# Weight units of a decoder block loaded two at a time, as 1 MB with rows of 8 KB

## The chip, the cores and the metric

The kernel runs on the 8 cores of one Trainium2 chip. Every core computes 64 of the 512 tokens and reads all the weights for itself; nothing is exchanged between cores. The metric is the device time of the slowest core in microseconds (us). The kernel before takes 979.88 us, the median of three runs (976.84 to 980.04).

## The reference

One decoder block in float32, on 512 tokens of 2048 features. In short:

```python
proj = rms_norm(x) @ w_in                       # 10800 columns: qa fa ia ga qb kc vc ks vs kw vw gates merge_a merge_b
ya = (norm(hgrn2(qa, fa, ia)) * silu(ga)) @ w_proj_a      # gated linear recurrence, 8 heads
yb = nsa(qb, kc, vc, ks, vs, kw, vw, gates) @ w_proj_b    # attention: compressed, selected, window
h  = x + rms_norm((sigmoid(merge_a) * ya + sigmoid(merge_b) * yb) @ w_out)
out = h + rms_norm((silu(rms_norm(h) @ w_gate) * (rms_norm(h) @ w_up)) @ w_down)   # 5632 hidden
```

## The kernel before, in words

**Units.** All large weights are cut into 512 units of 128 x 1024 float32, 512 KB each. The host lays them in one array `w` in the order in which they are used (`weight_stream`, the list `STREAM`), each unit contiguous, so that the row of one partition is 4 KB long and the 128 rows of a unit lie back to back. Only the units "X" (token-major x, eight of them) come from another array.

**Stages.** The stream begins with the projections of all tokens (rounds C, F0, F1, K, V), whose weights are split in a high and a low part by ScalarE and VectorE for three matmuls each, mixed with blocks that only the core's own 64 tokens need. Then come X and I (the recurrence's values) with the B projection's blocks `pb0` to `pb3` between them. From unit 200 on all units are used directly, once, for the own 64 tokens: the A projection `pa0` to `pa3` (16 units), `o0` to `o3` (32), the feed-forward's gate and up blocks `g0`, `u0` to `g10`, `u10` (176), and `d0` to `d3` (88): 312 units.

**Slots.** A unit lands in one of 40 slots of 4 KB a partition. The stream starts with a ring of 9 slots; when other buffers have had their last reader, their space is handed over to the ring (`handed_back`, lines 184 to 189), and six `passing` slots are used once. From unit 250 on, the ring has 34 slots: the unit that used a slot before is the one 34 places earlier. Slots with neighbouring numbers mostly lie side by side in the buffer memory, but not everywhere: slots 8 and 9, 18 and 19, 24, 25, 26, 33 and others have a gap or other space between them. Lines 375 to 394 walk through the stream and give each unit its slot (`slot_of`), the unit before it in that slot (`before`), and the count of loads on the slot's semaphore (`use_of`). Each slot has its own semaphore `landed[r]`.

**Order of the work.** One queue, SP's, issues all unit loads in the order of the stream (lines 428 to 448). Ahead of each load it waits until TensorE has done with the slot's previous unit (`wait_unit`, lines 400 to 404: line 402 and 404 are its waits), so a load goes out as soon as its own slot is free and the hardware queue takes it (line 437). TensorE waits for the landing of each unit ahead of its first matmul (`own_whole`, line 898, and `project`, line 642; all matmuls are recorded under line 508) and counts the unit as done after its last. The end of the kernel is the last `d3` unit, then the norm and the store of four pieces. The POOL queue issues a few small loads beside it, `x_own` (64 rows of 8 KB) among them.

Of the kernel before, what the change touches and what calls it, by code (L numbers as in the profile page):

```python
# [21 lines left out]
F32 = mybir.dt.float32  # L22
F32R = mybir.dt.float32r
# [3 lines left out]
ACT = mybir.ActivationFunctionType  # L27
# [3 lines left out]
P = 128  # L31
# [21 lines left out]
UNIT = 1024  # L53
SPLIT_RING = 3
SPLIT_AHEAD = 5
X_AHEAD = 10
RAW_BASE = 12 - SPLIT_RING
Z_AT = 129.8125
# [34 lines left out]
def weight_stream():  # L93
    stream, rest = [], []
    for name, own, between in ROUNDS:
        rest += [(b, q) for b in own for q in range(n_units(b))]
        for q in range(8):
            stream.append((name, q))
            stream += rest[:between[q]]
            rest = rest[between[q]:]  # L100
    assert not rest
    stream += [(b, q) for b in AFTER_ROUNDS for q in range(8)]
    for d in range(DT):
        if d % 2 == 0:
            stream.append(("X", d // 2))
        stream.append(("I", d))
        if d < 12:
            stream.append((FILLERS[d // 4], d % 4))
    order = FILLERS[3:] + LATE + [f"o{j}" for j in range(4)]
    for j in range(FB):  # L110
        order += [f"g{j}", f"u{j}"]
    order += [f"d{j}" for j in range(4)]
    for b in order:
        stream += [(b, q) for q in range(n_units(b))]
    return stream


STREAM = weight_stream()
AT = {s: u for u, s in enumerate(STREAM)}
# [43 lines left out]
X_FREE = ("V", 7)  # L163
HEADS_FREE, Y_FREE = ("X", 0), ("I", 15)
FIRST_PASSING = ("pa2", 2)
# [3 lines left out]
    0, 128, 256, 384, 832, 864, 896, 904, 912, 944, 976, 980)  # L169


def hybrid_block(nc, w, x_t, x_tok, x_own, w_gate, vecs, consts, mask, rope_k, pe, w2, b2, g_post, g_postf, out):
    with ExitStack() as ctx:
        def sem(name):
            return ctx.enter_context(nc.semaphore(name))
# [3 lines left out]
        def at(name, shape, dt, kb):  # L179
            return nc.alloc_sbuf_tensor_at(name, shape, dt, offset=base + int(kb * KB))  # L180


        slot_at = [4 * (SPLIT_RING + r) for r in range(RAW_BASE)]
        handed_back = {}
        for reader, places in ((X_FREE, [48 + 4 * r for r in range(16)]),
                               (HEADS_FREE, [121] + [Z_AT + kb for kb in (44, 48, 68, 72)]),
                               (Y_FREE, [0, 4, 8, 112])):
            handed_back[AT[reader]] = list(range(len(slot_at), len(slot_at) + len(places)))
            slot_at += places

        passing = [len(slot_at) + n for n in range(6)]
        slot_at += [Z_AT + kb for kb in (28, 32, 36, 40, 52, 56)]

        raw = [at(f"w_raw{r}", [P, UNIT], F32, kb) for r, kb in enumerate(slot_at)]

        low = [at(f"w_lo{r}", [P, UNIT], F32R, kb) for r, kb in enumerate(slot_at)]
        whi = [at(f"w_hi{r}", [P, UNIT], F32R, 4 * r) for r in range(SPLIT_RING)]
        XH = at("x_hi", [P, DT, T], F32R, 48)
        XL = at("x_lo", [P, DT, T], F32R, 80)
# [127 lines left out]
        vec_in, con_in, cmp_in, kd_kcs_in = (sem(n) for n in ("vec_in", "con_in", "cmp_in", "kd_then_kcs_in"))  # L327

        small_loads = [(s, 1) for s in x_in] + [(wg_in, 1), (mask_in_s, 1), (vec_in, 1), (con_in, 1)]
        landed = [sem(f"unit_landed{r}") for r in range(RAW_BASE)] + [s for s, loads in small_loads]  # L330
        landed += [sem(f"unit_landed{r}") for r in range(len(landed), len(slot_at))]
        hi_ready, lo_ready, unit_done, bank_done = sem("hi_ready"), sem("lo_ready"), sem("unit_done"), sem("bank_done")
# [39 lines left out]
        block = ctx.enter_context(nc.Block())  # L372


        slot_of, before, use_of = [], [], []
        last, uses = {}, {RAW_BASE + n: loads for n, (s, loads) in enumerate(small_loads)}
        ring = list(range(RAW_BASE))


        freed_by = {r: reader for reader, slots in handed_back.items() for r in slots}  # L380
        freed_by.update({r: AT[HEADS_FREE] for r in passing})
        for u in range(len(STREAM)):
            for reader in [v for v in handed_back if v <= last.get(ring[0], -1)]:
                ring = handed_back.pop(reader) + ring
            if 0 <= u - AT[FIRST_PASSING] < len(passing):
                r = passing[u - AT[FIRST_PASSING]]
            else:
                r = ring.pop(0)
                ring.append(r)
            slot_of.append(r)  # L390
            before.append(last.get(r))
            uses[r] = uses.get(r, 0) + 1
            use_of.append(uses[r])
            last[r] = u

        def wait_split(engine, u):

            engine.wait_ge(lo_ready, SPLIT_NO[u] + 1)

        def wait_unit(engine, u):  # L400

            engine.wait_ge(unit_done, u + 1)
            if DIRECT[u]:
                engine.wait_ge(even_done, DIRECT_NO[u] + 1)
# [20 lines left out]

        @block.sync
        def _(sp):
            def load(u):
                r = slot_of[u]
                if before[u] is not None:  # L430

                    wait_unit(sp, before[u])
                elif r >= RAW_BASE:

                    wait_unit(sp, freed_by[r])
                name, q = STREAM[u]
                sp.dma_start(raw[r][:], x_tok[q] if name == "X" else w[u]).then_inc(landed[r], 16)  # L437

            sp.dma_start(vec[:], vecs).then_inc(vec_in, 16)
            for u, (name, q) in enumerate(STREAM):  # L440
                if u < 8:
                    sp.dma_start(XS[:, 2 * u:2 * u + 2, :], x_t[2 * u:2 * u + 2].rearrange("k p t -> p k t")).then_inc(x_in[u], 16)
                load(u)
                if u == 8:
                    sp.dma_start(con[:], consts).then_inc(con_in, 16)
                    sp.dma_start(wgf[:], w_gate).then_inc(wg_in, 16)
                if (name, q) == ("C", 7):
                    sp.dma_start(mask_in[:], mask).then_inc(mask_in_s, 16)
            for c in range(4):
                sp.wait_ge(y_ready, c + 1)  # L450
                sp.dma_start(out[:, c * T:(c + 1) * T], Y[:, c * T:(c + 1) * T]).then_inc(stored, 16)
            sp.wait_ge(stored, 64)
# [53 lines left out]
        def _(pe_):  # L506
# [132 lines left out]

            def project(u, d):  # L640

                pe_.wait_ge(landed[slot_of[u]], 16 * use_of[u])
                pe_.wait_ge(yf_ready, d + 1)
                for hp in range(4):
                    for half in range(2):
                        h = 2 * hp + half
                        done = mm(ps[OWN * half:OWN * half + OWN, 2, hp * P:(hp + 1) * P], YF[d % 2][:, h * OWN:(h + 1) * OWN],
                                  raw[slot_of[u]][:, h * P:(h + 1) * P], d == 0 and hp == 0, d == DT - 1)
                        if hp == 3:
                            done.then_inc((even_done, unit_done)[half], 1)  # L650
# [244 lines left out]
            def own_whole(u, name, q, tokens, bank, last_q):  # L895

                side(name, q, 0)
                pe_.wait_ge(landed[slot_of[u]], 16 * use_of[u])
                for j in range(2):
                    done = mm(ps[OWN * j:OWN * (j + 1), bank, :], tokens[:, 2 * q + j, :],  # L900
                              raw[slot_of[u]][:, j * T:(j + 1) * T], q == 0, q == last_q)
                    done.then_inc((even_done, unit_done)[j], 1)
# [22 lines left out]
            for u, (name, q) in enumerate(STREAM):  # L925
                if name in ROUND_NAMES:
                    all_tokens(u, name, q)
                elif name in OWN_BLOCKS:
                    n = OWN_BLOCKS.index(name)
# [26 lines left out]
                elif name in LATE:  # L956
                    n = LATE.index(name)
# [51 lines left out]
        def _(act):  # L1009
            act_fn = nc.scalar.activation  # L1010
# [5 lines left out]
            def split_hi(n):  # L1016
                u = SPLIT_UNITS[n]
                r = slot_of[u]
                if n >= SPLIT_RING:

                    act.wait_ge(unit_done, SPLIT_UNITS[n - SPLIT_RING] + 1)
                act.wait_ge(landed[r], 16 * use_of[u])
                act_fn(whi[n % SPLIT_RING][:], raw[r][:], ACT.Copy).then_inc(hi_ready, 1)  # L1023

            def round_x(g):
                act.wait_ge(x_in[g], 16)
# [340 lines left out]
        def _(dve):  # L1367
            tt, ts, stt = nc.vector.tensor_tensor, nc.vector.tensor_scalar, nc.vector.scalar_tensor_tensor
            MUL, ADD, SUB, MAX = ALU.mult, ALU.add, ALU.subtract, ALU.max
# [5 lines left out]
            def split_lo(n):  # L1375
                r, p = slot_of[SPLIT_UNITS[n]], n % SPLIT_RING
                dve.wait_ge(hi_ready, n + 1)
                tt(low[r][:], raw[r][:], whi[p][:].bitcast(F32), SUB).then_inc(lo_ready, 1)  # L1378

            def rest_x(g):  # L1380
                for k in (2 * g, 2 * g + 1):
# [404 lines left out]
            for c in range(4):  # L1786
                v = Y[:, c * T:(c + 1) * T]
# [112 lines left out]
```

## Time and profile before

| | before |
|---|---|
| median of three runs | 979.88 us |
| profiled execution: its own time | 974.38 us |
| span of its slowest core (core 3; all: 963.9 to 972.6) | 972.6 us |
| TensorE matmuls busy | 863.9 us (89%) |
| VectorE, ScalarE, GpSimd busy | 254.4, 204.8, 28.9 us |
| DMA: moved, mean rate | 277.34 MB, 285 GB/s |

The span, cut in 40 equal slices of 24.3 us, shows where the work lies. Digits are busy tenths of a slice, PEclk is the TensorE clock granted in tenths, DMA the busy share of the core's 16 DMA engines:

```profile
PE   8999999999999999999998999997777777776675
PEld 7766775656666665466663343322221122211110
DVE  5657343323446543451123020000000000000001
PEclk8999999999999998999999999999999999999999
DMA  8957557878776458949999999999999999999995
GB/s 259 324 163 240 190 177 227 299 272 283 274 267 205 165 193 271 336 152 293 338 326 334 325 339 327 332 332 327 330 331 329 335 335 329 338 326 336 331 325 191
```

### The profile page before, as it was taken

To read this page: it belongs to the slowest core of one execution; us is meant where nothing else is said; L and a number is where in the kernel's file an instruction comes from. 1 tells how busy PE (TensorE), PEld (TensorE's weight loads), DVE (VectorE), ACT (ScalarE), POOL (GpSimd) and SP (SyncE) were. 2 spreads that over 40 slices of the span, in tenths; PEclk is the share of its full clock that TensorE was granted. 3 is DMA by queue.
4 is the path that set the end of the run, shared out by engine and by line. 5 is a ranking of instruction groups with operands and counts; after the bars stand their busy time and mean duration, and the time that the engine had idled before them with its cause. 6 is when DMAs were issued, how large, how long until landed. Compare 5 with 4: busy or idle time off the path is not lost.

```text
span 972.6 us, 11196 instructions; the slowest of 8 cores (963.9 to 972.6 us)
## 1 busy us (share of the span) xinstructions
PE 863.9 (89%) x4411; PEld 437.6 (45%) x4411; DVE 254.4 (26%) x434; ACT 204.8 (21%) x325; POOL 28.9 (3%) x29
## 2 busy tenths in 40 slices
PE   8999999999999999999998999997777777776675
PEld 7766775656666665466663343322221122211110
DVE  5657343323446543451123020000000000000001
ACT  3624342113142233454220221010000001000000
POOL 5400000000000000000000000000000000000000
PEclk8999999999999998999999999999999999999999
DMA  8957557878776458949999999999999999999995
GB/s 259 324 163 240 190 177 227 299 272 283 274 267 205 165 193 271 336 152 293 338 326 334 325 339 327 332 332 327 330 331 329 335 335 329 338 326 336 331 325 191
DMA packets 77571, 277.34 MB, mean 285 GB/s; under 512 B 8768, under 2 KB 8816, under 8 KB 77456
## 3 DMA queue, kind: packets, MB, share of 16 engines
q1 hardware_dynamic: 76800, 274.38, 84.6%
q0 software_dynamic: 720, 2.26, 0.9%
q8 instruction: 35, 0.57, 0.3%
q14 instruction: 16, 0.13, 0.0%
HBM read 275.03 MB, written 0.52 MB: 283 GB/s over the span
## 4 chain that ended last, share of the span: by engine, by line
PE 50%; DMA 31%; DVE 1%; ACT 1%; issue 1%; DVEq 0%; SPq 0%; ACTq 0%
PE ps L508 49%; DMA w_raw<-in_w 31%; PE ps L561 1%; DVEq L1373 0%; DVE y L1788 0%; DVE own_out L1742 0%; ACT own_out L1293 0%; ACT own_out L1060 0%; SPq L437 0%; DVE merge_gates_first L1744 0%; ACT junk L1169 0%; ACT w_hi L1023 0%; PE ps L740 0%; DVE h L1709 0%; DVE merge_gates_second L1754 0%
## 5 line engine op out<-in xcount | busy, mean ns | idle before, releaser
L508 PE MATMUL ps<-w_raw,h_gained 128*64 128x512 f32 x704 | 181.2, 623 | 43.3 <-DMA w_raw<-in_w 42.1
L508 PE MATMUL ps<-w_raw,hidden 128*64 128x512 f32 x352 | 96.8, 626 | 39.0 <-DMA w_raw<-in_w 38.6
L508 PEld LDWEIGHTS ps<-w_raw,h_gained 128*64 128x64 f32 x704 | 41.4, 138 | 164.8 <-DMA w_raw<-in_w 106.4
L1378 DVE TENSOR_TENSOR w_lo<-w_raw,w_hi 128x1024 fp32r<-128x1024 f32 x56 | 71.8, 1285 | 152.2 <-ACT w_hi L1023 151.9
L508 PE MATMUL ps<-w_raw,own_x 128*64 128x512 f32 x448 | 109.6, 613 | 0.0
L508 PE MATMUL ps<-x_hi,w_hi 128*128 128x512 f32 x256 | 104.5, 414 | 3.6 <-ACT w_hi L1023 3.3
L508 PE MATMUL ps<-x_lo,w_hi 128*128 128x512 f32 x256 | 100.0, 396 | 0.0
L508 PE MATMUL ps<-x_hi,w_lo 128*128 128x512 f32 x256 | 98.7, 390 | 0.0
L1023 ACT ACTIVATE w_hi<-w_raw 128x1024 fp32r<-128x1024 f32 x56 | 59.4, 1060 | 145.4 <-DMA w_raw<-in_w 124.8
L508 PEld LDWEIGHTS ps<-w_raw,hidden 128*64 128x64 f32 x352 | 19.0, 136 | 114.2 <-DMA w_raw<-in_w 93.1
L1725 DVE TENSOR_SCALAR up_out<-ps,rstd_h 128x512 f32<-128x512 f32 x11 | 8.3, 751 | 208.1 <-PE ps L508 208.1
L508 PEld LDWEIGHTS ps<-x_hi,w_hi 128*128 128x128 f32 x256 | 49.0, 192 | 30.1 <-issue 15.1
L508 PEld LDWEIGHTS ps<-x_lo,w_hi 128*128 128x128 f32 x256 | 49.1, 192 | 9.3
L508 PEld LDWEIGHTS ps<-x_hi,w_lo 128*128 128x128 f32 x256 | 48.1, 188 | 10.5
L508 PEld LDWEIGHTS ps<-w_raw,own_x 128*64 128x64 f32 x448 | 27.6, 137 | 50.1 <-issue 49.8
L1332 ACT ACTIVATE own_out<-ps,rstd_h 128x512 f32<-128x512 f32 x11 | 7.6, 689 | 175.7 <-PE ps L508 175.7
L508 PE MATMUL ps<-w_raw,merged 128*64 128x512 f32 x128 | 31.3, 597 | 0.0
L1350 ACT ACTIVATE own_out<-ps 128x512 f32<-128x512 f32 x4 | 2.4, 598 | 129.0 <-PE ps L508 129.0
L1766 DVE TENSOR_TENSOR y<-ps,g_postf 64x512 f32<-64x512 f32 x4 | 2.7, 683 | 102.4 <-ACT junk L1169 102.4
L508 PE MATMUL ps<-w_hi,x_hi 128*128 128x512 f32 x64 | 27.0, 422 | 0.0
L508 PE MATMUL ps<-att_hi,w_hi 128*128 128x512 f32 x64 | 26.8, 419 | 0.0
L508 PE MATMUL ps<-att_hi,w_lo 128*128 128x512 f32 x64 | 25.2, 393 | 0.0
(293 smaller groups left out, 862.2 us busy)
## 6 DMA issues: line engine op xcount, KB each, us to landing
w_raw<-in_w SPq DMA_DIRECT2D x504, 512.0 KB, 17.8
x_in<-in_x_t SPq DMA_DIRECT2D x8, 512.0 KB, 14.2
w_raw<-in_x_tok SPq DMA_DIRECT2D x8, 512.0 KB, 12.4
cmp_in_k<-cmp_in_k POOLq DMA_DIRECT2D x2, 256.0 KB, 4.2
cmp_in_v<-cmp_in_v POOLq DMA_DIRECT2D x2, 256.0 KB, 5.6
rope_k<-in_rope_k POOLq DMA_DIRECT2D x1, 512.0 KB, 4.7
x_own<-in_x_own POOLq DMA_DIRECT2D x1, 512.0 KB, 8.8
out<-y SPq DMA_DIRECT2D x4, 128.0 KB, 2.3
```

The costliest lines, as they stand in the source:

```text
L508: return nc.tensor.matmul(o, l, r, start=start, stop=stop, skip_group_check=True)
L561: o = nc.tensor.transpose(ps[:, 5, c * P:(c + 1) * P], PB[k % 3][:, c * P:(c + 1) * P], ident)
L1023: act_fn(whi[n % SPLIT_RING][:], raw[r][:], ACT.Copy).then_inc(hi_ready, 1)
L1332: act_fn(og[j % 2][:], ps[:, 4 * (j % 2), :], ACT.Identity, scale=rh[:]).then_inc(gate_out, 1)
L1350: act_fn(ob[j % 2][:], ps[:, j % 2, :], ACT.Copy).then_inc(d_out, 1)
L1378: tt(low[r][:], raw[r][:], whi[p][:].bitcast(F32), SUB).then_inc(lo_ready, 1)
L1725: ts(ou[j % 2][:], ps[:, 4 * (j % 2) + 1, :], rh[:], None, MUL).then_inc(up_out, 1)
L1766: tt(Y[:, j * T:(j + 1) * T], ps[0:OWN, 2 + j % 2, :], GPF[:, j * T:(j + 1) * T], MUL).then_inc(d_gained, 1)
```

## The change

From the first unit of `pa0` (unit 200) to the third-last of the stream, a unit whose slot lies right behind the slot of the unit before it is no longer loaded by itself: the two go in one load of 1 MB, if the first isn't already the second of another pair. The host stores such two units interleaved, so that each partition's row is 8 KB, one unit's 4 KB behind the other's. The plan moves ahead of the kernel function (`plan_slots`) and gives for each unit the slot whose semaphore counts its landing (`lands`). The slots of one run of neighbouring places become slices of one tensor. A pair waits for both of its slots, then issues one load; both units' readers wait on the first slot's semaphore.

```diff
+        if FIRST_TWO < u <= LAST_TWO and r and slot_at[r] == slot_at[r - 1] + 4 and lands[u - 1] == slot_of[u - 1] == r - 1:
+
+            lands.append(r - 1)
+            use_of.append(use_of[u - 1])
+        else:
+            uses[r] = uses.get(r, 0) + 1
+            lands.append(r)
+            use_of.append(uses[r])
+        last[r] = u
...
+def with_next(u):
+    return u + 1 < len(STREAM) and LANDS[u + 1] == SLOT_OF[u] != SLOT_OF[u + 1]
...
+                    two[r + n] = rows[:, n * UNIT:(n + 2) * UNIT]
...
             def load(u):
                 r = slot_of[u]
-                if before[u] is not None:
-
-                    wait_unit(sp, before[u])
-                elif r >= RAW_BASE:
-
-                    wait_unit(sp, freed_by[r])
+                if lands[u] != r:
+                    return
+                wait_free(u)
+                if with_next(u):
+                    wait_free(u + 1)
+                    both = w[u:u + 2].rearrange("u p f -> (u p f)").rearrange("(p f) -> p f", p=P)
+                    sp.dma_start(two[r], both).then_inc(landed[r], 16)
+                    return
...
-                pe_.wait_ge(landed[slot_of[u]], 16 * use_of[u])
+                pe_.wait_ge(landed[lands[u]], 16 * use_of[u])
...
+    for u in range(len(STREAM)):
+        if with_next(u):
+            stream[u:u + 2] = np.concatenate([stream[u], stream[u + 1]], axis=1).reshape(2, P, UNIT)
```

`FIRST_TWO` is unit 200 and `LAST_TWO` unit 509 of 0 to 511. Matmuls, their order and all other engines' work are unchanged.

## Rows read from the trace of the kernel before

**Rows 1.** The page's chain that ended last, shares of the span by engine

```profile
PE 50%; DMA 31%; DVE 1%; ACT 1%; issue 1%; DVEq 0%; SPq 0%; ACTq 0%
```

**Rows 2.** That chain in order of time, from 640 us: start us, us, what

```profile
639.38 7.04 PE ps L508 x29
646.43 18.98 DMA w_raw<-in_w
665.45 0.75 PE ps L508 x3
...
945.56 17.00 DMA w_raw<-in_w
962.61 1.13 PE ps L508 x4
```

**Rows 3.** Stretches of core 3: us, each engine's busy us, then PEclk, DMA share, GB/s

```profile
447.00:500.00 53.00, 53.00 (x359) 35.90 (x356) 10.28 (x11) 19.36 (x25) 0.00 (x0) 1.00 1.01 330
500.00:560.00 60.00, 54.83 (x264) 21.96 (x266) 12.60 (x23) 10.13 (x26) 1.54 (x3) 0.97 1.00 330
560.00:640.00 80.00, 78.78 (x372) 31.61 (x370) 9.49 (x20) 13.88 (x30) 0.00 (x0) 0.97 1.00 331
640.00:957.00 317.00, 235.64 (x946) 59.87 (x942) 11.43 (x19) 13.39 (x27) 0.00 (x0) 0.99 1.00 332
```

**Rows 4.** Stretches of cores 0 and 1, early, late and at the end

```profile
core 0: us, PE busy (x) PEld busy (x) DVE busy (x) ACT busy (x) POOL busy (x), PEclk, DMA share, GB/s
8.00:28.00 20.00, 18.34 (x77) 13.64 (x78) 14.41 (x12) 7.91 (x10) 15.35 (x9) 1.00 0.99 322
30.00:44.00 14.00, 14.00 (x60) 9.78 (x59) 10.91 (x11) 10.95 (x15) 5.64 (x4) 1.00 1.00 316
600.00:900.00 300.00, 234.38 (x974) 64.72 (x972) 13.08 (x22) 16.06 (x30) 0.00 (x0) 0.99 1.00 332
952.00:956.00 4.00, 2.98 (x13) 0.59 (x10) 0.00 (x0) 0.60 (x1) 0.00 (x0) 1.00 0.06 26
...
core 1: us, PE busy (x) PEld busy (x) DVE busy (x) ACT busy (x) POOL busy (x), PEclk, DMA share, GB/s
8.00:28.00 20.00, 18.01 (x72) 14.57 (x72) 14.41 (x11) 8.60 (x11) 14.93 (x8) 0.91 1.02 321
30.00:44.00 14.00, 14.00 (x60) 9.76 (x59) 10.90 (x11) 11.11 (x15) 5.63 (x4) 1.00 1.00 324
600.00:900.00 300.00, 233.33 (x970) 64.18 (x966) 13.09 (x22) 16.73 (x32) 0.00 (x0) 0.99 1.00 332
952.00:956.00 4.00, 2.99 (x12) 0.59 (x12) 0.00 (x0) 0.00 (x0) 0.00 (x0) 1.00 1.03 420
```

**Rows 5.** Packets of core 3 in 700:800 and 520:540; the page's issue row of `x_in`

```profile
DMA packets 9084, 33.11 MB, mean 331 GB/s; under 512 B 1009, under 2 KB 1009, under 8 KB 9081
...
DMA packets 1739, 6.46 MB, mean 323 GB/s; under 512 B 214, under 2 KB 230, under 8 KB 1674
...
x_in<-in_x_t SPq DMA_DIRECT2D x8, 512.0 KB, 14.2
```

**Rows 6.** SP's waits in 440:560; landings in 380:420; issues and landings in 460:480 and 700:800

```profile
SPq L404 <- PE ps L508: 56.4, 46, 6.2
...
DMA to landing us min/median/max: 3.3/15.4/19.1
...
L437 SPq DMA_DIRECT2D w_raw<-in_w x16: 327/446/773, 462.1 to 477.9; - x16
DMA to landing us min/median/max: 7.4/10.2/17.3
...
L437 SPq DMA_DIRECT2D w_raw<-in_w x63: 383/1302/3852, 698.8 to 799.1; - x63
DMA to landing us min/median/max: 17.8/19.1/21.4
```

**Rows 7.** TensorE: gate and up group; `w_raw`'s matmuls in 940:972; waits in 760:900

```profile
L508 PE MATMUL ps<-w_raw,h_gained 128*64 128x512 f32 x704 | 181.2, 623 | 43.3 <-DMA w_raw<-in_w 42.1
...
L508 PE MATMUL ps<-w_raw,hidden x64: 592/618/643, 939.8 to 963.1; 128*64 128x512 f32 x64
...
PE ps L508 <- DMA w_raw<-in_w: 37.0, 65, 2.3
```

More of the change, by code:

```diff
@@ L169, with plan_slots @@
     0, 128, 256, 384, 832, 864, 896, 904, 912, 944, 976, 980)
+SMALL_LOADS = 12
+FIRST_TWO, LAST_TWO = AT["pa0", 0], len(STREAM) - 3
+def plan_slots():
+    slot_at = [4 * (SPLIT_RING + r) for r in range(RAW_BASE)]
+    handed_back = {}
+    for reader, places in ((X_FREE, [48 + 4 * r for r in range(16)]),
+                           (HEADS_FREE, [121] + [Z_AT + kb for kb in (44, 48, 68, 72)]),
+                           (Y_FREE, [0, 4, 8, 112])):
+        handed_back[AT[reader]] = list(range(len(slot_at), len(slot_at) + len(places)))
+        slot_at += places
+    passing = [len(slot_at) + n for n in range(6)]
+    slot_at += [Z_AT + kb for kb in (28, 32, 36, 40, 52, 56)]
+    slot_of, before, use_of, lands = [], [], [], []
+    last, uses = {}, {RAW_BASE + n: 1 for n in range(SMALL_LOADS)}
+    ring = list(range(RAW_BASE))
+    freed_by = {r: reader for reader, slots in handed_back.items() for r in slots}
+    freed_by.update({r: AT[HEADS_FREE] for r in passing})
+    for u in range(len(STREAM)):
+        for reader in [v for v in handed_back if v <= last.get(ring[0], -1)]:
+            ring = handed_back.pop(reader) + ring
+        if 0 <= u - AT[FIRST_PASSING] < len(passing):
+            r = passing[u - AT[FIRST_PASSING]]
+        else:
+            r = ring.pop(0)
+            ring.append(r)
+        slot_of.append(r)
+        before.append(last.get(r))
+        if FIRST_TWO < u <= LAST_TWO and r and slot_at[r] == slot_at[r - 1] + 4 and lands[u - 1] == slot_of[u - 1] == r - 1:
+            lands.append(r - 1)
+            use_of.append(use_of[u - 1])
+        else:
+            uses[r] = uses.get(r, 0) + 1
+            lands.append(r)
+            use_of.append(uses[r])
+        last[r] = u
+    return slot_at, slot_of, before, use_of, lands, freed_by
+SLOT_AT, SLOT_OF, BEFORE, USE_OF, LANDS, FREED_BY = plan_slots()
+def with_next(u):
+    return u + 1 < len(STREAM) and LANDS[u + 1] == SLOT_OF[u] != SLOT_OF[u + 1]
 def hybrid_block(nc, w, x_t, x_tok, x_own, w_gate, vecs, consts, mask, rope_k, pe, w2, b2, g_post, g_postf, out):
@@ L180, in at @@
             return nc.alloc_sbuf_tensor_at(name, shape, dt, offset=base + int(kb * KB))
[L183 to L196, printed above, removed]
+        slot_at, slot_of, before, use_of, lands, freed_by = SLOT_AT, SLOT_OF, BEFORE, USE_OF, LANDS, FREED_BY
+        raw, low, two = [], [], {}
+        for r, kb in enumerate(slot_at):
+            if r and kb == slot_at[r - 1] + 4:
+                continue
+            count = next(n for n in range(1, len(slot_at) + 1) if slot_at[r + n:r + n + 1] != [kb + 4 * n])
+            rows = at(f"w_raw{r}", [P, count * UNIT], F32, kb)
+            rests = at(f"w_lo{r}", [P, count * UNIT], F32R, kb)
+            for n in range(count):
+                raw.append(rows[:, n * UNIT:(n + 1) * UNIT])
+                low.append(rests[:, n * UNIT:(n + 1) * UNIT])
+                if n + 1 < count:
+                    two[r + n] = rows[:, n * UNIT:(n + 2) * UNIT]
         whi = [at(f"w_hi{r}", [P, UNIT], F32R, 4 * r) for r in range(SPLIT_RING)]
@@ L329, in hybrid_block @@
         small_loads = [(s, 1) for s in x_in] + [(wg_in, 1), (mask_in_s, 1), (vec_in, 1), (con_in, 1)]
+        assert len(small_loads) == SMALL_LOADS
         landed = [sem(f"unit_landed{r}") for r in range(RAW_BASE)] + [s for s, loads in small_loads]
@@ L372, in hybrid_block @@
         block = ctx.enter_context(nc.Block())
[L375 to L394, printed above, removed]
         def wait_split(engine, u):
@@ L427, in _, with wait_free @@
         def _(sp):
-            def load(u):
+            def wait_free(u):
                 r = slot_of[u]
@@ L435, in load @@
                     wait_unit(sp, freed_by[r])
+            def load(u):
+                r = slot_of[u]
+                if lands[u] != r:
[6 more added lines that the diff above has]
+                    return
                 name, q = STREAM[u]
-                sp.dma_start(raw[r][:], x_tok[q] if name == "X" else w[u]).then_inc(landed[r], 16)
+                sp.dma_start(raw[r], x_tok[q] if name == "X" else w[u]).then_inc(landed[r], 16)
             sp.dma_start(vec[:], vecs).then_inc(vec_in, 16)
@@ L897, in own_whole @@
                 side(name, q, 0)
-                pe_.wait_ge(landed[slot_of[u]], 16 * use_of[u])
+                pe_.wait_ge(landed[lands[u]], 16 * use_of[u])
                 for j in range(2):
@@ L1022, in split_hi @@
                 act.wait_ge(landed[r], 16 * use_of[u])
-                act_fn(whi[n % SPLIT_RING][:], raw[r][:], ACT.Copy).then_inc(hi_ready, 1)
+                act_fn(whi[n % SPLIT_RING][:], raw[r], ACT.Copy).then_inc(hi_ready, 1)
             def round_x(g):
@@ L1377, in split_lo @@
                 dve.wait_ge(hi_ready, n + 1)
-                tt(low[r][:], raw[r][:], whi[p][:].bitcast(F32), SUB).then_inc(lo_ready, 1)
+                tt(low[r], raw[r], whi[p][:].bitcast(F32), SUB).then_inc(lo_ready, 1)
             def rest_x(g):
@@ L1866 @@
             stream[u] = wide[name][2 * P * q:2 * P * (q + 1)].reshape(2, P, 512).transpose(1, 0, 2).reshape(P, UNIT)
+    for u in range(len(STREAM)):
+        if with_next(u):
+            stream[u:u + 2] = np.concatenate([stream[u], stream[u + 1]], axis=1).reshape(2, P, UNIT)
     x = a["x"][0]
```

## The prediction, made before the changed kernel had run

> **What bounds the kernel now.** I read the chain of waits first. Followed back from the last instruction it is 50% TensorE and 31% landing of `w_raw` [rows 1]. The two follow each other: until 646 us the chain is TensorE, and from there to 962.6 us it is one landing after another, with a piece of TensorE of a few us between them [rows 2]. The table of stretches says what the DMA did meanwhile: from 447 us to 957 us its engines are busy all the time (share 1.00 to 1.01) and move 330 to 332 GB/s in every stretch, also in those where TensorE is still the later of the two (53.00 of 53 us, 78.78 of 80 us) [rows 3]. TensorE eats stock there that was loaded ahead; at 646 us the stock is gone, and in 640 to 957 us it works 235.6 of 317 us. So everything behind about 447 us ends when the bytes have come: the end is set by the rate of the loads, and TensorE has about 80 us of slack behind 640 us.
>
> What holds the rate at 332 GB/s? At the end of the run one sees it. Cores 0 and 1 both get 332 GB/s in 600 to 900 us. In 952 to 956 us core 0 has finished (26 GB/s), and core 1, with the same loads of 512 KB and rows of 4 KB, moves 420 GB/s [rows 4]. The 16 DMA engines of a core can thus do 420 GB/s with these very rows and load sizes. While both cores of a pair load, what binds is something that they share, at 664 GB/s for the two. One unit of 512 KB (524,288 bytes) costs 1.579 us shared and 1.248 us alone.
>
> **The parts of the change.** I applied the rule of the diff to the slot list by hand. Of the 312 units from pa0 on, 254 come in 127 pairs and 58 stay single, because a neighbour slot is missing or the last two units are left out. Bytes are the same; 312 loads become 185; a row in memory and in the buffer grows from 4 KB to 8 KB for 254/312 = 81% of the bytes. Their time now is 254 x 1.579 = 401 us. A change of the shared rate by 1% is worth 4.0 us.
>
> *Half as many transfers, half as many rows.* A window of 100 us holds 9084 packets, 1009 of them under 512 B: that is 63 loads x 16 engines of closing markers and 8075 rows of 4 KB [rows 5]. In 520 to 540 us, when `x_own` with its 64 rows of 8 KB comes, 1739 - 1674 = 65 packets are of 8 KB and more: an 8 KB row is one packet here. So packets in this stage nearly halve. Is a packet a cost? Alone the engines are 27% faster with the same packets, so this work fits in the time for which each engine waits on the shared limit. The trace also has rows of 2 KB: in 8 to 28 us the loads of `x_in` (eight of 512 KB, rows of 2 KB, issued by turns with units, [rows 5]) are about half of the bytes, and the pair moves 322 + 321 = 643 GB/s; in 30 to 44 us, nearly all rows of 3 to 4 KB, it moves 316 + 324 = 640 GB/s [rows 4]. Twice the rows for half of the bytes cost nothing that one sees. Both stages are 3% under the later 664, with or without short rows. I take 0 for this edit. The bounds: for a gain, that the shared limit vanished altogether, (1.579 - 1.248) x 254 = 84 us, of which TensorE's slack lets through about 80; for a loss, the lowest of these rates with share 1.00, 316 GB/s or 1.659 us a unit, +20 us. Near these zeros stand the two ends that I carry on: the 3% between 643 and 664 (1.631 against 1.579 us a unit), read as a price of rows or as something that a pattern can lose: 0.052 us a unit either way, 13 us.
>
> The trace shows 332 GB/s a core with both loading. The Trainium skill's page "HBM Reference" (section Access) puts each core's share at about 358 GB/s when both stream, and "DMA: Bandwidth & Descriptors" (Rules for kernel authors) wants at least 1 MiB a DMA for the most bandwidth. By these two a pair that reached 358 would cost 1.464 us a unit, and 29 us would go. The trace agrees with the shared limit and not with its size; no row here shows a load of 1 MB.
>
> *The wait for two slots.* A pair is issued when the second slot is free, so the first unit goes later, at the time of the second. Where it could matter is 468 to 560 us: there the queue waits for TensorE (46 waits, 56.4 us, the longest 6.2 us) and a load lands a median 10.2 us after its issue, at the least 7.4 us [rows 6]. Late, in 700 to 800 us, a landing takes 19.1 us, 12 units' time, and an issue itself 1302 ns: the queue is full, slots have long been free, and the ring of 34 units leaves room even with 12 loads of 1 MB under way. For the DMA to run dry, the added wait (one unit of TensorE, 1 to 3 us) must be longer than the stock under way: 7.4 us less the 3.3 us that a load takes at the least [rows 6] is 4.1 us. Taken: 0; bounds 0 and 3 us (one dry spell of the longest added wait). The issues themselves get fewer, and SP isn't what anything waits for.
>
> *The first unit of a pair lands with the second.* TensorE starts it 1.58 us later. In the DMA-bound stage that is idle time moved, not added: two units bring 2 x 1.03 us of work (181.2 us over 176 units, [rows 7]) in 3.16 us. Only at the end does it count: u 508 and 509 come together, then 510 and 511 singly. The last load lands at 962.56 us and TensorE needs 1.13 us more [rows 2]. Of the slow core the last units come at the lone rate, 1.25 us apart, hardly more than a unit of TensorE (two by two matmuls of 618 ns [rows 7], 1.24 us), so TensorE keeps up to a unit of arrears: +1.0 us, between 0 and 1.3. The wait on the clock: TensorE's gaps grow from 0.5 to about 1.1 us; it has now gaps of up to 2.3 us in 760 to 900 us [rows 7] at a granted clock of 0.99 [rows 3, 4], the upper of its two levels. Nothing taken. Until 468 us nothing changes.
>
> **The sum.** 0 (rows and transfers) + 0 (slots) + 1.0 (end) = +1.0 us on the profiled execution's 974.4 us (span 972.6 and 1.8 around it): 975.4. That execution lies 5.5 us under the median of the three timed runs, 979.9. On that: 980.9, and since one of the three is at 976.8 I say 980.
>
> **Rivals.** *B, rows or transfers do cost in the shared state.* If all of the 3% in 8 to 28 us were the price of 2 KB rows, units all of such rows would cost 0.104 us more for 8 more rows an engine, 13 ns a row; 4 rows fewer a unit give 0.052 x 254 = -13 us: 968, its own range 951 to 976. For it: the queue is never empty, so any saving on the bytes' path goes straight to the end, and TensorE has room. Against: 30 to 44 us is as slow without the short rows, and the lone core shows spare speed. The skill's rule above would make this case 951.
>
> *C, longer rows are served worse by what the two cores share.* Each engine then works on regions twice as far from its neighbours', and each turn holds the path for twice as long. Place: 468 us to the end; price, at the 643 GB/s that the pair has also shown at share 1.00: +13 us, 994; own range 984 to 1001. It decides from a loss of 1.2% on (4.9 us of 401). For it: the pair's rate isn't one number, 640 to 664 [rows 4]; in 520 to 540 us, with the only 8 KB rows, core 3 has 323 GB/s [rows 5], 3% low. Against: that is one window, and the rows of a load lie back to back in memory in either kernel.
>
> *D, the loads are not what they say*, long rows being cut to 4 KB: 980. Against: the 65 long packets. *E, the slot waits run the DMA dry* for some 3 us in 468 to 560 us: 983.
>
> **Chances.** Forecast A 0.42, B 0.35, C 0.17, D 0.04, E 0.02. Bound for "no change" is 0.5%, 4.9 us, about what can be measured here. Faster: nearly all of B and 0.02 of A, 0.36. Slower: nearly all of C, 0.02 of A, half of E, 0.19. Within: 0.45. A's own range is 975 to 985. The range has to take most of B and half of C: 966 to 988 leaves about 0.10 out on each side.
>
> **What would show it.** Packets in a window of 100 us fall from 9084 to about 5400; the stretches of 600 to 900 us still read 331 to 333 GB/s a core at share 1.00 (A), over 340 (B), under 328 (C). In 468 to 560 us the share stays at 1.00; a share under 0.98 would be E. Landing rises from 19 us towards 30, as 12 loads now are more bytes. The last `w_raw` landing to the end of TensorE grows from 1.13 to some 2 us. The forecast is wrong if the rate moves by over 1.2%, and the lone core's rate at the end (420 before) tells whether the engines or the shared part moved.

## The result, and the profile after

The changed kernel takes 970.16 us, the median of four runs (969.3 to 972.53), beside 978.74 us for the kernel before (976.84 to 980.04). The ratio is 0.9916 with a 95% interval of 0.9898 to 0.9933: faster by 8 us, 0.8%. The forecast was "no change", 980 us; the time lies in the stated range, but on the side of rival B. The two profiled executions show less than the timed runs: 972.53 us (span 970.7, core 1) against 974.38, which lies below all four timed runs of the kernel before. So the question is also whether the 8 us are real; the same kernel run again in two later groups of runs, on two chips, gave 0.994 and 0.992 (below). In some executions the cores of one die show a lower clock and take some per cent longer: these are left out of all ratios here, which leaves three executions of e3 and two each of e5 and e7, and where the trace is of such an execution (e3) cores 0 to 3, the die that was not so disturbed, are read.

The stretches of core 1 of the changed kernel (us, each engine's busy us, then PEclk, DMA share, GB/s), to be laid beside [rows 3]:

```profile
447.00:500.00 53.00, 53.00 (x352) 35.96 (x348) 10.29 (x11) 18.68 (x24) 0.00 (x0) 1.00 1.00 329
500.00:560.00 60.00, 54.84 (x250) 21.06 (x250) 12.10 (x23) 10.09 (x26) 1.54 (x3) 0.91 1.00 329
560.00:640.00 80.00, 78.79 (x377) 31.74 (x374) 9.99 (x21) 12.71 (x28) 0.00 (x0) 0.98 1.00 335
640.00:950.00 310.00, 221.94 (x936) 68.98 (x934) 11.42 (x19) 14.48 (x28) 0.00 (x0) 0.96 1.00 335
600.00:900.00 300.00, 228.14 (x990) 74.55 (x987) 12.40 (x21) 16.42 (x30) 0.00 (x0) 0.97 1.00 336
```

The DMA is as busy as before, and what it moves on this core has gone from 331 or 332 to 335 or 336 GB/s once the pairs are the bulk of it (334 to 336 over the eight cores in 600 to 900 us). No new idle time of the DMA has come in up to 950 us.

The page's issue rows (engine, count, KB each, median us to landing), then the packets and SP's 1 MB issues (ns, least, median, most) and landings in 700 to 800 us, to be laid beside [rows 5] and [rows 6]:

```profile
w_raw<-in_w SPq DMA_DIRECT2D x127, 1024.0 KB, 27.8
w_raw<-in_w SPq DMA_DIRECT2D x250, 512.0 KB, 8.1
...
DMA packets 5479, 33.65 MB, mean 336 GB/s; under 512 B 607, under 2 KB 607, under 8 KB 2141
...
L477 SPq DMA_DIRECT2D w_raw<-in_w x27: 354/2516/6427, 697.4 to 796.5; - x27
DMA to landing us min/median/max: 25.2/29.7/35.2
```

There are the 127 loads of 1 MB. Of 5479 packets 3338 are of 8 KB; before there were 9084 for about the same bytes. A landing takes 29.7 us in place of 19.1.

The last two pieces of the chain of waits that carry the units, beside the last two of [rows 2]:

```profile
933.38 24.79 DMA w_raw<-in_w
958.21 3.70 PE ps L551 x16
```

TensorE does 16 matmuls, four units, without a wait behind this landing; before it had four matmuls and 1.13 us. But this landing is not the last one. It is the last pair's, and two single units are still under way. These are their issues (the first and last start, then the time to landing), and TensorE's weight load for the last unit, which waited for that unit:

```profile
L480 SPq DMA_DIRECT2D w_raw<-in_w x2: 2672/2701/2730, 936.2 to 939.0; - x2
DMA to landing us min/median/max: 21.7/22.4/23.2
...
960.71 0.27 PEld L551 LDWEIGHTS ps<-w_raw,hidden 128*64 128x64 f32 x4 [0.58 <-DMA w_raw<-in_w]
```

The last unit was issued at 939.0 and landed 21.7 us later, at 960.7; TensorE ended its 3.70 us at 961.9, 1.2 us behind that. So the last landing came 1.9 us earlier than on the slowest core before (960.7 against 962.56), and next to nothing was lost behind it.

Something else costs at the end. A load has landed when the last of the 16 DMA engines has done its part (16 closing markers a load [rows 5]), and the engines do not end together. These are the 8 us ahead of the last landing, on core 3 before and on core 1 after:

```profile
954.50:962.50 8.00, 6.80 (x26) 1.19 (x24) 0.00 (x0) 0.00 (x0) 0.00 (x0) 1.00 0.62 255
952.60:960.60 8.00, 6.48 (x32) 1.66 (x26) 0.00 (x0) 0.00 (x0) 0.00 (x0) 1.00 0.33 135
```

The engines are busy 0.62 of this time before and 0.33 after (over the eight cores 0.62 to 0.78, and 0.31 to 0.64). By these two lines 2.3 us more of an engine's time are idle, which takes back a part of what the higher rate gave in this execution. Why the engines end further apart, no run here shows.

### The profile page after: what moved, and what is told of

It is laid out like the page before. It is cut to its first block, busy times and chain, and to the rows that moved or that the text cites. A ratio compares the mean times of both kernels' runs of the same rounds, so it can differ in the third digit from the quotient of the medians.

```text
span 970.7 us, 11072 instructions; the slowest of 8 cores (964.1 to 970.7 us)
## 1 busy us (share of the span) xinstructions
PE 852.7 (88%) x4411; PEld 447.6 (46%) x4411; DVE 254.1 (26%) x434; ACT 204.2 (21%) x325; POOL 28.9 (3%) x29
## 4 chain that ended last, share of the span: by engine, by line
PE 49%; DMA 32%; DVE 1%; ACT 1%; issue 1%; DVEq 0%; SPq 0%; ACTq 0%
PE ps L551 48%; DMA w_raw<-in_w 32%; PE ps L604 1%; DVEq L1416 0%; ACT w_hi L1066 0%; DVE y L1831 0%; DVE own_out L1785 0%; ACT own_out L1336 0%; ACT own_out L1103 0%; SPq L480 0%; DVE merge_gates_first L1787 0%; DVE w_lo L1421 0%; ACT junk L1212 0%; PE ps L783 0%; DVE h L1752 0%
## 5 line engine op out<-in xcount | busy, mean ns | idle before, releaser
L551 PE MATMUL ps<-w_raw,h_gained 128*64 128x512 f32 x704 | 174.5, 628 | 48.3 <-DMA w_raw<-in_w 48.1
L551 PE MATMUL ps<-w_raw,hidden 128*64 128x512 f32 x352 | 90.3, 624 | 42.9 <-DMA w_raw<-in_w 42.6
L551 PEld LDWEIGHTS ps<-w_raw,h_gained 128*64 128x64 f32 x704 | 46.4, 141 | 157.0 <-DMA w_raw<-in_w 81.1
L551 PEld LDWEIGHTS ps<-w_raw,hidden 128*64 128x64 f32 x352 | 23.3, 140 | 106.8 <-DMA w_raw<-in_w 70.1
L551 PE MATMUL ps<-w_raw,merged 128*64 128x512 f32 x128 | 33.7, 638 | 0.0
```

Source lines behind the costliest of these rows:

```text
L551: return nc.tensor.matmul(o, l, r, start=start, stop=stop, skip_group_check=True)
```

## The experiments

Theories at the start: R, the 8 KB rows lift the shared rate; N, fewer and larger transfers (or more bytes under way) do. What these runs measured, against the kernel before in the same group of runs:

| run | load, row | ratio (95%) | GB/s a core in 600 to 900 us |
|---|---|---|---|
| e0, the changed kernel | 1 MB, 8 KB | 0.994 (0.9917 to 0.9963) | 339 or 340 |
| e1 | 1 MB, 4 KB | 1.0012 (0.9996 to 1.0028) | 333 or 334 |
| e2, last 14 units single | 1 MB, 8 KB | 0.9935 (0.991 to 0.9959) | 339 or 340 |
| e3, up to four units | 2 MB, 16 KB | 0.9931 (0.9899 to 0.9964) | 341 or 342 |
| e4, the kernel before | 512 KB, 4 KB | 968.5 against 970.3 us, one execution | 332 to 334 |
| e5 | 512 KB, 2 KB | 991.5 and 993.0 against 970.3 us: 1.023 | 317 to 320 |
| e6 | 512 KB, 4 KB every 8 KB | 1.0067 (1.0052 to 1.0082) | 332 to 334 |
| e7 | 512 KB, 8 KB, 64 partitions | 1.2273 (1.2205 to 1.2341) | 238 to 255 |
| f0, the changed kernel | 1 MB, 8 KB | 0.9922 (0.9902 to 0.9943) | 337 or 338 |
| f1, fours in the middle | up to 2 MB, 16 KB | 0.992 (0.9896 to 0.9943) | 339 to 341 |
| f2, as e2 | 1 MB, 8 KB | 0.9914 (0.9897 to 0.993) | 337 or 338 |

e0 to e3 ran on one chip, e4 to e7 on a second, f0 to f2 on a third; compare within a group, since the changed kernel's own rate differs between the groups (first profile 335, e0 340, f0 338 GB/s) by as much as the edit gives.

**e0, the changed kernel again.** No edit.

> The changed kernel once more, unedited, as the reference for the others of this call: ratio to the kernel before 0.992 (0.990 to 0.993 measured first), a shared rate of 335 GB/s a core in 600 to 900 us against 332, and 3.7 us from the last landing to the end of TensorE's unit work against 1.13. If the gain of 8 us was the luck of one chip, the ratio comes out at 0.997 to 1.000, which is what the profiled executions alone (972.5 against 974.4) would give.

0.994: the gain is real, 5.8 us here (3.6 to 8.1). The rate is 339 or 340 GB/s on all eight cores.

**e1, 1 MB loads with 4 KB rows.** This splits R from N.

```diff
-                    both = w[u:u + 2].rearrange("u p f -> (u p f)").rearrange("(p f) -> p f", p=P)
-                    sp.dma_start(two[r], both).then_inc(landed[r], 16)
+                    both = w[u:u + 2].rearrange("u p f -> p u f")
+                    sp.dma_start(two[r].rearrange("p (u f) -> p u f", u=2), both).then_inc(landed[r], 16)
```

> The same 127 loads of 1 MB, but each unit stored as before, so that a load has 256 rows of 4 KB. Theory R (the 8 KB row is what lifts the shared rate): the rate falls back to 332 GB/s and the time to that of before or slightly above, since the late landing of a pair's first unit stays: ratio 0.998 to 1.003. Theory N (fewer and larger transfers, or more bytes under way, lift it): the rate stays at 335 and the ratio at 0.992.

Core 1 of e0, in 600 to 900 us, and the packets of its slowest core in 700 to 800 us:

```profile
600.00:900.00 300.00, 230.14 (x994) 74.53 (x992) 13.08 (x22) 16.44 (x31) 0.00 (x0) 0.96 1.00 340
...
DMA packets 5556, 34.19 MB, mean 342 GB/s; under 512 B 617, under 2 KB 617, under 8 KB 2153
```

The same of e1:

```profile
600.00:900.00 300.00, 230.48 (x969) 75.33 (x967) 13.08 (x22) 16.44 (x31) 0.00 (x0) 0.94 0.99 334
...
DMA packets 8738, 33.35 MB, mean 333 GB/s; under 512 B 604, under 2 KB 604, under 8 KB 8735
```

Both have the same number of loads (604 and 617 closing markers, where the kernel before had 1009) and about the same bytes under way. What differs is 8134 rows of 4 KB against 3403 of 8 KB and 1536 of 4 KB, and with it the rate. N falls: half the transfers alone are worth nothing that this run shows (1.0012), and R stands. From e1 to e0 the time falls by 7.0 us. The Trainium skill, page "DMA: Bandwidth & Descriptors", section Rules for kernel authors, asks for at least 1 MiB a DMA; in this kernel, whose queue is never empty, the run shows no gain from that by itself.

**e2, the last 14 units single.**

```diff
-FIRST_TWO, LAST_TWO = AT["pa0", 0], len(STREAM) - 3
+FIRST_TWO, LAST_TWO = AT["pa0", 0], len(STREAM) - 15
```

> The changed kernel with the pairs ending 12 units earlier: the last 14 units are loaded singly. At the end of the changed kernel TensorE has four units left when the last load lands (16 matmuls, 3.70 us). If it is the last pair that lands behind the singles that follow it, the 3.70 us go back to about 1.1 and the kernel gains 2 to 3 us on the changed one (ratio 0.989). If the last units come late for another reason, the 3.7 us stay and the time is that of the changed kernel.

The last pieces of core 1's chain in e2:

```profile
929.79 18.34 DMA w_raw<-in_w
948.17 1.13 PE ps L551 x4
```

All eight cores are back at 1.13 us in the chain. But the kernel gained only 0.5 us on e0, not 2 to 3, well inside both intervals. The expectation took the pair's landing for the last one: the pair lands ahead of the two singles, so the 3.70 us behind it ran beside their landings. f2 repeats it below.

**e3, up to four units in a load.** The rule of the pairs with four in place of two (`r - lands[u - 1] < 4`), the host storing up to four units interleaved.

> Up to four neighbouring units in one load: 2 MB with rows of 16 KB. Theory R, rows cost in proportion to their number: the step from 8 to 16 KB gives half of the step from 4 to 8, the rate goes from 335 to about 336.5 and the ratio from 0.992 to 0.990, less what a later end takes (the last group's first unit waits for four). Theory S (the gain is one of the step to 8 KB alone, or of 1 MB): rate 335, time that of the changed kernel or 1 to 3 us worse at the end.

Core 1 of e3: 447 to 500 us, 600 to 900 us, and the end of its chain:

```profile
447.00:500.00 53.00, 53.00 (x360) 36.26 (x361) 10.28 (x11) 16.44 (x23) 0.00 (x0) 1.00 0.96 312
600.00:900.00 300.00, 236.97 (x990) 83.57 (x988) 13.07 (x22) 17.13 (x32) 0.00 (x0) 0.90 1.00 341
...
889.52 45.92 DMA w_raw<-in_w
935.48 15.48 PE ps L557 x56
```

The rate rises again, by less: 1048 rows an engine behind unit 200 against 1480 with pairs and 2496 before. The other side is seen too. In 447 to 500 us the share is 0.96 here and 0.93 to 0.96 on cores 0 to 3, where the kernel before has 0.99 to 1.01: the wait for up to four slots lets the DMA run dry for 2 to 4 us, rival E. The long last piece, 14 units in 15.48 us, is not lost time either. The last two units on this core:

```profile
L486 SPq DMA_DIRECT2D w_raw<-in_w x2: 1691/1981/2271, 918.6 to 920.4; - x2
DMA to landing us min/median/max: 29.4/29.6/29.9
```

The last one landed at 949.8, and TensorE ended at 951.0, again 1.2 us behind it. The time is that of the pairs.

**e4, the kernel before, for its profile on the second chip.** No edit.

> The kernel before, unedited, for its profile on this chip: the shared rate of its 512 KB loads with 4 KB rows in 600 to 900 us. The 1 MB loads with 4 KB rows had 334 GB/s a core. If the number of transfers is worth nothing, this reads 334 as well; if it is worth something, less, and then the row length is not all of the 340 that 8 KB rows had.

**e5, rows of 2 KB.** Edit of the kernel before; the host stores the two halves of each unit one behind the other.

```diff
+                if u >= AT["pa0", 0]:
+                    halves_of = w[u].rearrange("p f -> (p f)").rearrange("(h p f) -> p h f", h=2, p=P)
+                    sp.dma_start(raw[r][:].rearrange("p (h f) -> p h f", h=2), halves_of).then_inc(landed[r], 16)
+                    return
```

> The kernel before with every unit from pa0 on stored as two halves, so that each 512 KB load has 256 rows of 2 KB. If each row has a price in the shared state (4 to 8 KB gave 1.8%, that is 28 ns a unit for 4 rows fewer an engine, 7 ns a row), 8 rows more cost 56 ns a unit of 1.57 us: the rate falls from 334 to about 322 GB/s, and the time grows by 312 x 0.056 = 17 us, ratio 1.018. If the early stage with its 2 KB rows told the truth (643 against 640 GB/s a pair), nothing changes: 334, ratio 1.00.

Core 0 of e4, in the shared state and where it loads alone:

```profile
600.00:900.00 300.00, 239.01 (x988) 66.13 (x982) 13.09 (x22) 17.13 (x32) 0.00 (x0) 0.98 1.00 333
948.00:952.00 4.00, 3.30 (x14) 0.59 (x12) 0.00 (x0) 0.00 (x0) 0.00 (x0) 1.00 1.02 415
```

The same of e5:

```profile
600.00:900.00 300.00, 223.74 (x922) 60.54 (x918) 12.40 (x21) 14.78 (x27) 0.00 (x0) 0.99 1.01 319
970.00:974.00 4.00, 3.04 (x12) 0.59 (x12) 0.00 (x0) 0.00 (x0) 0.00 (x0) 1.00 1.05 402
```

This is the plainest of the runs: 22 us slower by 2496 rows an engine more, 8.8 ns a row. From the rates (333 and 319) the same comes out: 1.574 against 1.644 us a unit, 0.07 us for 8 rows, 8.7 ns. That the two halves of a unit lie 256 KB apart in memory is an unlikely cause: e1's two units lie 512 KB apart and have the rate of whole units.

From 4 to 8 KB the price is less certain. The rates of e1 and e0 (334 and 340) give 1.570 against 1.542 us a unit for 4 rows fewer in 81% of the units: 0.028 over 3.26, 8.6 ns. The rates of the first two profiles (332, and 334 to 336) give 3 to 6 ns. The times give 6.9 ns from e1 to e0 (7.0 us over 1016 rows an engine), and 8.4, 5.7 and 7.5 ns for the changed kernel against the kernel before in the three groups (8.6, 5.8 and 7.6 us). So it is a price of the same size; that it is the same number is not shown, as the intervals of these times are about 2 us wide to either side.

The price is there for a core that loads alone as well, where a unit with 2 KB rows takes 1.304 us and one with 4 KB rows 1.248 us [rows 4] to 1.263: 5 to 7 ns a row, from stretches of 4 us only, in whose first half the other core of the pair still moved some 50 GB/s.

**e6, 4 KB rows one every 8 KB.** Pairs stored as in the changed kernel, each unit loaded by itself (`SECONDS` lists the second units of pairs), on its own slot's semaphore.

```diff
+                if with_next(u) or u in SECONDS:
+                    v = u - (u in SECONDS)
+                    both = w[v:v + 2].rearrange("u p f -> (u p f)").rearrange("(p f) -> p f", p=P)
+                    sp.dma_start(raw[r], both[:, (u - v) * UNIT:(u - v + 1) * UNIT]).then_inc(landed[r], 16)
+                    return
```

> Pairs stored interleaved as in the changed kernel, but each unit loaded by itself as 128 rows of 4 KB, one every 8 KB. If it is the places in memory on which the engines work at a time (twice as far apart with 8 KB rows) that lift the rate, this has the 340 GB/s and a ratio of 0.99. If it is the row itself, the length of one packet, it stays at 334 and 1.00.

Core 0 of e6:

```profile
600.00:900.00 300.00, 236.65 (x968) 67.59 (x965) 12.40 (x21) 16.44 (x30) 0.00 (x0) 0.96 1.00 333
```

The rate is that of the kernel before. The places in memory alone give nothing; the kernel even loses 0.7%, some 6.5 us. A part of this lies at the end, where the engines end far apart. The 8 us ahead of the last landing, on core 0 of e4 and on core 0 of e6:

```profile
947.90:955.90 8.00, 6.64 (x26) 1.19 (x24) 0.00 (x0) 0.00 (x0) 0.00 (x0) 1.00 0.69 279
954.20:962.20 8.00, 6.94 (x28) 1.19 (x24) 0.00 (x0) 0.00 (x0) 0.00 (x0) 1.00 0.36 148
```

That is 2.6 us of an engine's time (over the cores 0.25 to 0.42 here against 0.49 to 0.81). Another 1.5 us are in 447 to 560 us, where the cores' mean rate is 327 against 332 GB/s. The rest is open.

**e7, 8 KB rows in loads of 64 partitions.** The semaphore's count is raised for the second load, which the lines shown leave out.

```diff
-                    sp.dma_start(two[r], both).then_inc(landed[r], 16)
+                    for h in range(2):
+                        sp.dma_start(two[r][64 * h:64 * h + 64], both[64 * h:64 * h + 64]).then_inc(landed[r], 16)
```

> Rows of 8 KB without loads of 1 MB: each pair is loaded as two loads of 64 partitions, 512 KB each. If the row alone lifts the rate, this has 340 GB/s and a ratio of 0.994. If the number of transfers counts beside it, the rate lies between 334 and 340. If 64 partitions at a time are slower for a reason of their own, it falls below 334 and tells nothing on the rows.

Core 0 of e7:

```profile
600.00:900.00 300.00, 200.23 (x706) 60.56 (x704) 10.55 (x18) 10.94 (x20) 0.00 (x0) 0.83 1.02 255
```

The third case of its expectation: with 64 partitions at a time a quarter of the rate is gone, and of rows it tells nothing. So that 8 KB rows do their work in 512 KB loads is not shown; e1 and e5 are what stands for the row.

**f0, the changed kernel on the third chip.** No edit.

> The changed kernel again as the reference of this call: 1016 rows an engine fewer than before. With 2 KB rows 2496 rows an engine more cost 22 us, 8.8 ns a row; by that price -8.9 us, and +2.6 us for the late end: -6.3 us, ratio 0.9935.

0.9922, the forecast of 0.9935 within its interval.

**f1, a try at a better kernel.** As e3, with this limit for the units in a load:

```diff
+TOGETHER = lambda u: 2 if u < AT["g0", 0] else 4 if u < 458 else 2 if u < 498 else 1
```

> A try at a better kernel: pairs up to the feed-forward, then up to four units a load, from unit 458 on pairs again and the last 14 units singly. 1208 rows an engine, 1288 fewer than before. At 8.8 ns a row -11.3 us with the end of before (1.13 us): ratio 0.988. If what the 2 MB loads did to the end and to TensorE (lower granted clock, up to 15 us of stock unworked when the last group lands) comes from the fours in the middle and not from those at the end, the ratio stays at 0.993 or worse.

Core 1 of f1 in 560 to 640 us, then core 3, its slowest, in 560 to 640 and 600 to 700 us and the end of its chain:

```profile
560.00:640.00 80.00, 78.03 (x378) 31.57 (x375) 9.49 (x20) 13.77 (x30) 0.00 (x0) 0.98 1.00 341
...
560.00:640.00 80.00, 79.17 (x327) 32.24 (x325) 9.09 (x19) 11.63 (x27) 0.00 (x0) 0.80 0.99 326
600.00:700.00 100.00, 100.00 (x414) 36.02 (x412) 5.86 (x10) 7.72 (x14) 0.00 (x0) 0.85 1.00 339
...
937.90 17.67 DMA w_raw<-in_w
955.61 1.13 PE ps L557 x4
```

The end is in order on all cores (1.13 us) and the rate is 339 to 341 GB/s, and the ratio is still 0.992, not 0.988. The dry spell of e3 isn't there (pairs stand in that stage). In this execution a part of the missing gain shows on cores 2 and 3. Their granted clock is 0.80 in 560 to 640 us, so TensorE gives slots back later, a load of four units waits for four of them, and less is under way (on core 3 a load lands a median 17.0 us after its issue, on core 1 32.3 us): there they move 327 and 326 GB/s where cores 0 and 1 move 344 and 341 at 0.96 and 0.98. That is 3.5 us of bytes on core 3, and it and core 2 end last (964.1 and 965.6 us, the other cores 955.4 to 961.6). Pairs at the same clock of 0.80, cores 0 and 1 of f0, still had 336. Whether this is why 272 to 304 fewer rows an engine than in f0 and f2 bring nothing in the other executions of f1 isn't shown.

**f2, pairs with the last 14 units single, beside f0.** The edit of e2.

> Pairs with the last 14 units single, once more, beside the changed kernel on the same chip. 1512 rows an engine, 984 fewer than before: -8.7 us at 8.8 ns, and the end of before: ratio 0.991, 2.3 us ahead of the changed kernel. If it is again only 0.5 us ahead, the 3.7 us at the end are not wholly lost time.

0.9914 against 0.9922 for f0, 0.8 us, inside both intervals. The landings say why it isn't 2.6. The last pieces of core 3's chain in f0, and its last two units:

```profile
925.12 25.50 DMA w_raw<-in_w
950.66 3.71 PE ps L551 x16
...
L480 SPq DMA_DIRECT2D w_raw<-in_w x2: 2850/2871/2892, 927.7 to 930.7; - x2
DMA to landing us min/median/max: 22.4/23.3/24.1
```

and the last pieces in f2:

```profile
936.74 17.38 DMA w_raw<-in_w
954.17 1.13 PE ps L551 x4
```

In f0 the last unit landed at 953.1 and TensorE ended at 954.4, 1.2 us later; in f2 the last unit landed at 954.1 and TensorE needed 1.13 us more. So pairs at the end cost about 0.1 us behind the last landing, and there were no 2.6 us to have back. No version beats the changed kernel beyond the interval.

## Why the prediction was wrong

**What bounds the kernel: right.** The DMA's share is 1.00 from 447 us to the end in both, and a changed rate went to the end.

**"I take 0 for this edit": the step that failed.** By e5's price it should have been 254 units x 4 rows x 8.7 ns = 8.8 us, against a measured -8.6 us between the medians. (That these agree so well is in part luck: the two later groups gave 5.8 and 7.6 us.) Two readings led to the zero. The first was that the lone core's 420 GB/s show the engines' own work to lie hidden in the wait on the shared limit. That does not follow: e5 shows a row's price of 8.7 ns in the shared state and of 5 to 7 ns alone. In both states the price comes on top of what the bytes take; it is not covered by it. The second was the pair of early stretches in [rows 4]. Their packets, which I had not counted (core 0, 8 to 28 us, then 30 to 44 us):

```profile
DMA packets 2575, 6.44 MB, mean 322 GB/s; under 512 B 224, under 2 KB 224, under 8 KB 2574
...
DMA packets 1308, 4.43 MB, mean 316 GB/s; under 512 B 147, under 2 KB 147, under 8 KB 1308
```

2351 rows for 6.44 MB are 779 more than at 4 KB (1572), 49 an engine: by 8.7 ns 0.4 us of the 20, 2%. The four figures of [rows 4] that I compared differ among themselves by 2.5% (316 to 324), and in another execution of the same kernel core 0 has 310 in the second stretch. A comparison that could have shown 2% at best, between stretches that scatter by as much, was read as zero, where 1.2% of the rate decided between the cases.

**Rival B: right in its mechanism.** It had 13 ns a row and 968 us; the runs say 8.8 ns from 2 to 4 KB and 6 to 8 from 4 to 8 KB by the times, and the time is 970.2. Of its two causes, rows or transfers, it is the rows (e1). That its number came so near is partly luck: it put the whole 3% of the early stretch down to rows, which by 8.7 ns explain 2% of it, and 30 to 44 us is as slow with hardly a row too many (1161 for 4.43 MB, 80 more than at 4 KB).

**The 29 us by the Trainium skill's figures** (about 358 GB/s a core with both streaming, page "HBM Reference", section Specifications (TRN2), where the prediction names another section) did not come: the traces stay at 334 to 340, with 16 KB rows at 342.

**Rival C: refuted,** the rate rose with the row wherever two lengths were compared, from 2 to 16 KB. **D: refuted** by the 3338 packets of 8 KB. **E: hardly with pairs** (share 1.00 in 447 to 560 us on core 1 above, 0.97 to 1.00 over the cores of e0, at most some 1 us more idle than before), but with fours (0.93 to 0.96).

**Waits for two slots: 0, right within about 1 us. The end: +1.0,** where the runs show +0.1 (1.2 us from the last landing to the end of TensorE's units, against 1.13). The prediction took 1.24 us for a unit of TensorE; behind the pair's landing four of them took 3.70 us, 0.92 each, which is faster than the units land. What it did not have is that the 16 engines end further apart, some 2 us in the first profile. **Landing** "towards 30 us": 29.7. **Packets** "about 5400": 5479. The sign by which I wanted to tell A from B, 331 to 333 against over 340 GB/s, left out the 335 and 336 that came: the 1.2% from which it decides is 336. The other sign, the lone core's rate at the end, has not moved, but could not say much, as only four of the last ten units come in pairs. Core 5 of e0, with the other core of its pair nearly done, against 420 before:

```profile
941.00:945.00 4.00, 2.49 (x10) 0.40 (x8) 0.00 (x0) 0.00 (x0) 0.00 (x0) 1.00 1.01 419
```

Two things in the text ahead of the prediction need a word. Slots 8 and 9, and 18 and 19, do lie side by side in the buffer; what keeps them from being a pair is that the ring does not use them one behind the other. And 58 units stay single for either of these reasons. The count of 127 pairs is right.

## What to carry to other kernels

When the DMA queue is never empty and the end waits for bytes, count the rows each engine moves and give each its price: here some 6 to 9 ns, about 0.5% of a 512 KB unit's 1.575 us for each of the 8 rows that an engine has in it. Making rows longer (the host's layout decides) paid, making loads larger with the same rows did not. Don't gather so many units that the wait for free slots lets the queue run dry; from 8 KB on the runs showed no further gain. And look up the last landing itself: the chain of waits may stop at an earlier one.

## What the runs showed of the hardware that I had not expected

- A row costs 8.8 ns an engine beside its bytes from 2 to 4 KB, and 6 to 8 ns by the times from 4 to 8 KB, also while two cores share a limit. Whether it is spent in the DMA engine or in the memory isn't settled: only the length was changed, and the spacing (e6) ruled out as the source of the gain.
- A load of 64 partitions with 8 KB rows ran at 238 to 255 GB/s, at a DMA share of 1.02, where 128 partitions have 340.
- The 16 DMA engines of a core do not end together: in the last 8 us they were busy 0.62 to 0.78 of the time in the kernel before, 0.31 to 0.64 with pairs (0.45 to 0.82 in e0), and 0.25 to 0.42 with 4 KB rows one every 8 KB (e6).
- TensorE's granted clock was lower with the larger loads in the executions shown, in 600 to 900 us on cores 0 to 3: 0.98 or 0.99 in the kernel before, 0.96 or 0.97 with pairs, and 0.90 or 0.91 with fours. But it also varies by core and execution for the same kernel (0.90 and 0.91 on two cores of e4), so this is no more than seen together. Where the loads bound the kernel it cost no time that these runs could tell; with fours and 0.80 in 560 to 640 us it did (f1).
